# The last two expert pairs' rows added by gated one-hot products, loaded rows weighted by diagonal gate products in the same PSUM banks

### What is the reference?

```python
def hierarchical_moe(h, ...):
    ...
    weights = (g_w * e_w)                 # (256, 2): the two gates of each token
    order = jnp.argsort(expert); inv = jnp.argsort(order)
    xs = tok[order // TOP_K]              # 512 rows, sorted by expert
    hg = lax.ragged_dot(xs, w_gate, sizes)
    hu = lax.ragged_dot(xs, w_up, sizes)
    ys = lax.ragged_dot(jax.nn.silu(hg) * hu, w_down, sizes)
    ys = ys[inv].reshape(N, TOP_K, D)
    return jnp.einsum('nkd,nk->nd', ys, weights)

    y = hierarchical_moe(h, ...)
    x = x + ga2 * rmsnorm(y, ln2_post)    # out
```

### What does the change do?

Pair 14's scatter goes; its places in `spread` are filled with zeros ahead as pair 15's were. `prior_rows` is made for pair 14 as `last_rows` for pair 15, and `on_diagonal` holds four diagonal matrices of gates (two tiles, two choices). TensorE sums everything of a tile in two PSUM banks: pair 14 by `prior_rows` around the last turn, then the loaded rows by the diagonal matrices, and pair 15 by `last_rows`. ScalarE and VectorE read those banks in place of weighted rows in `yl`, and ScalarE squares by halves.

```diff
--- before.py
+++ after.py
@@ -78,7 +78,8 @@
 RESID_BANK = [(4, 5), (6, 7)]
 LOGIT_BANK, CONST_BANK = 2, 3
 ROW_GAIN1, ROW_GAIN5, ROW_GAIN2, ROW_SHIFT = range(4)
-LAST_BANK = [(1, 2), (0, 3)]
+SUM_BANK = [(0, 3), (4, 5)]
+AHEAD = (NPAIR - 2, NPAIR - 1)
 SORT_BANK = [0, 1, 2, 7, 3, 6, 4, 5]
 OPEN_BANK = [2, 3, 4, 5, 6, 7, 2, 3]
 HEADS = [0, 4, 1, 5, 2, 6, 3, 7]
@@ -395,7 +396,8 @@
         wrow_f, wskip = sb("wrow_f", [P, OVER], at=m), sb("wskip", [P, OVER], at=m)
         dest = sb("dest", [P, len(Y_ORDER)], U32, at=m)
         inv, skip = sb("inv", [P, len(Y_ORDER)], at=m), sb("skip", [P, len(Y_ORDER)], at=m)
-        ss = sb("ss", [P, 2], at=m)
+        ss = sb("ss", [P, 8], at=m)
+        matched = sb("matched", [P, 2], at=m)
         m = [htk_at, htk_at + 16 * D]
         sg, hu = sb("sg", [P, 256], at=m), sb("hu", [P, 256], at=m)
         hut = sb("hut", [P, 2, 2, P], at=m)
@@ -416,6 +418,8 @@
         xsl = over_tile("xsl", (xhi_at, 4 * KT * T), [P, 2, 2, KT, CAP])
         Yb = over_tile("Yb", (XN_at, 4 * KT * T), [P, 2, D])
         last_rows = over_tile("last_rows", (rs_at, 8 * T), [P, SLOTS])
+        on_diagonal = over_tile("on_diagonal", (wo_at + 4 * 8 * CW, 4 * 4 * P), [P, 2, 2, P])
+        prior_rows = over_tile("prior_rows", (wo0_at + 4 * 8 * CW, 4 * T2), [P, T2])
         Xtok = over_tile("Xtok", (XT_at, 4 * KT * T), [P, 2, D])
         xT = over_tile("xT", (XN_at, 4 * KT * T), [P, KT, T2])
         last_free = over_tile("last_free", (XN_at, 4 * KT * T), [P, 8 * CW])
@@ -1081,8 +1085,8 @@
                 kind, _, e = CHUNKS[n][0]
                 u = EXPERT_BUFFER[n - EXPERTS_AT]
                 sp.dma_start(ebuf[u], expert_rows(kind)[P * e:P * e + P, :]).then_inc(ebuf_sem[u], 16)
-            sp.wait_ge(s_scat[0], 16 * (len(Y_ORDER) // 2))
-            sp.wait_ge(s_scat[1], 16 * (len(Y_ORDER) // 2))
+            sp.wait_ge(s_scat[0], 16 * (len(Y_ORDER) // 2 - 1))
+            sp.wait_ge(s_scat[1], 16 * (len(Y_ORDER) // 2 + 1))
             for t in range(2):
                 for j in range(2):
                     r0 = T2 * j + P * t
@@ -1229,11 +1233,12 @@
             pool.wait_ge(s_dest.sem, s_dest.after(0))
             pool.wait_ge(s_w_used.sem, s_w_used.after(CHUNKS[EXPERTS_AT + ONCE[2]]))
             fill(Yb[:, 1, :], 0.0)
-            pool.indirect_dma_start(out=spread[0:SLOTS, :], out_offset=bass.IndirectOffsetOnAxis(ap=dest[:, NPAIR - 1:NPAIR], axis=0),
-                                    in_=Yb[:, 1, :], in_offset=None, bounds_check=SLOTS - 1,
-                                    oob_is_err=False).then_inc(s_scat[1], 16)
+            for p in AHEAD:
+                pool.indirect_dma_start(out=spread[0:SLOTS, :], out_offset=bass.IndirectOffsetOnAxis(ap=dest[:, p:p + 1], axis=0),
+                                        in_=Yb[:, 1, :], in_offset=None, bounds_check=SLOTS - 1,
+                                        oob_is_err=False).then_inc(s_scat[1], 16)
             for p in range(NPAIR):
-                if p >= 1:
+                if 1 <= p < NPAIR - 1:
                     return_rows(PAIRS[p - 1])
                 f, q, kind = phase_at(p)
                 if phase_at(p + 2)[0] is not None:
@@ -1678,7 +1683,7 @@
                 else:
                     act.wait_ge(s_w_used.sem, s_w_used.after(("dn", 0, ab[1]), 0))
                 if y:
-                    act.wait_ge(s_scat[y % 2], 16 * (y // 2 + y % 2))
+                    act.wait_ge(s_scat[y % 2], 16 * (y // 2 + 2 * (y % 2)))
                 act.activation(Yb[:, y % 2, 0:512], ps[4 + 2 * (y % 2)][:, :], ACT.Copy).then_inc(s_y_left.sem, s_y_left.event(y))
 
             take_a(1)
@@ -1718,18 +1723,16 @@
                 if phase_at(p + 1)[2] == "ga":
                     take_over_a(phase_at(p + 1)[1])
             for t in range(2):
-                act.wait_ge(s_yl[t], 32)
-                act.wait_ge(s_tail_dve.sem, s_tail_dve.after("gates"))
-                act.activation(yl[:, t, 0, :], yl[:, t, 0, :], ACT.Copy, scale=rt[:, t, 107:108]).then_inc(s_tail_act.sem, s_tail_act.event("tail_a", t))
-            for t in range(2):
-                act.wait_ge(s_tail_dve.sem, s_tail_dve.after("tail_z", t, 1))
-                if t:
-                    act.wait_ge(s_tail_act.sem, s_tail_act.after("tail_sq", 0))
-                act.activation(junk[:, :], yl[:, t, 1, :], ACT.Square, accum_out=ss[:, t:t + 1]).then_inc(s_tail_act.sem, s_tail_act.event("tail_sq", t))
-                act.wait_ge(s_tail_act.sem, s_tail_act.after("tail_sq", t))
-                act.activation(ss[:, t:t + 1], ss[:, t:t + 1], ACT.Ln, bias=epst[:, 0:1], scale=1.0 / D).then_inc(s_tail_act.sem, s_tail_act.event("tail_ln", t))
+                act.wait_ge(s_resid.sem, s_resid.after("last", t, 0))
+                act.activation(junk[:, 0:512], ps[SUM_BANK[t][0]][:, :], ACT.Square, accum_out=ss[:, 4 * t:4 * t + 1]).then_inc(s_tail_act.sem, s_tail_act.event("tail_sq", t, 0))
+                act.wait_ge(s_tail_act.sem, s_tail_act.after("tail_sq", t, 0))
+                act.activation(ss[:, 4 * t + 2:4 * t + 3], ss[:, 4 * t:4 * t + 1], ACT.Identity, bias=epst[:, 0:1], scale=1.0 / D).then_inc(s_tail_act.sem, s_tail_act.event("tail_eps", t))
+                act.wait_ge(s_tail_dve.sem, s_tail_dve.after("tail_g", t, 1))
+                act.activation(junk[:, 512:1024], ps[SUM_BANK[t][1]][:, :], ACT.Square, accum_out=ss[:, 4 * t + 1:4 * t + 2]).then_inc(s_tail_act.sem, s_tail_act.event("tail_sq", t, 1))
+                act.wait_ge(s_tail_act.sem, s_tail_act.after("tail_sq", t, 1))
+                act.activation(ss[:, 4 * t + 1:4 * t + 2], ss[:, 4 * t + 1:4 * t + 2], ACT.Ln, bias=ss[:, 4 * t + 2:4 * t + 3], scale=1.0 / D).then_inc(s_tail_act.sem, s_tail_act.event("tail_ln", t))
                 act.wait_ge(s_tail_act.sem, s_tail_act.after("tail_ln", t))
-                act.activation(ss[:, t:t + 1], ss[:, t:t + 1], ACT.Exp, scale=-0.5).then_inc(s_tail_act.sem, s_tail_act.event("tail_rt", t))
+                act.activation(ss[:, 4 * t + 3:4 * t + 4], ss[:, 4 * t + 1:4 * t + 2], ACT.Exp, scale=-0.5).then_inc(s_tail_act.sem, s_tail_act.event("tail_rt", t))
 
 
         @block.vector
@@ -2520,13 +2523,8 @@
                 y = Y_ORDER.index(ab)
                 dve.wait_ge(s_w_used.sem, s_w_used.after(("dn", 0, ab[1]), 0))
                 if y:
-                    dve.wait_ge(s_scat[y % 2], 16 * (y // 2 + y % 2))
+                    dve.wait_ge(s_scat[y % 2], 16 * (y // 2 + 2 * (y % 2)))
                 dve.tensor_copy(Yb[:, y % 2, 512:1024], ps[5 + 2 * (y % 2)][:, :]).then_inc(s_y_right.sem, s_y_right.event(y))
-
-            def sum_rows(t):
-
-                dve.wait_ge(s_tail_act.sem, s_tail_act.after("tail_a", t))
-                dve.scalar_tensor_tensor(yl[:, t, 1, :], yl[:, t, 1, :], R(t, 108, 109), yl[:, t, 0, :], ALU.mult, ALU.add).then_inc(s_tail_dve.sem, s_tail_dve.event("tail_y", t))
 
             def overflow():
 
@@ -2574,30 +2572,29 @@
                 if p == 0:
                     dve.wait_ge(s_moe_sums.sem, s_moe_sums.after("inverted"))
                     row_of(0, ps[7][0:CAP, 0:NEXP:2], ps[7][CAP:P, 1:NEXP:2], slice(0, NEXP // 2))
-                    r(dve.tensor_scalar(last_rows[:, :], iota[:, :], 1.0, inv[:, NPAIR - 1:NPAIR], ALU.add, ALU.is_equal))
+                    r(dve.tensor_scalar(matched[:, :], inv[:, AHEAD[0]:AHEAD[1] + 1], -1.0, None, ALU.add))
                     overflow()
                 if p == 1:
                     gates()
                 if p == 2:
                     dve.wait_ge(s_moe_sums.sem, s_moe_sums.after("gates"))
-                    r(dve.tensor_tensor(last_rows[:, :], last_rows[:, :], ps[3][:, :], ALU.mult))
-                    dve.tensor_tensor(last_rows[:, 0:T2], last_rows[:, 0:T2], last_rows[:, T2:2 * T2], ALU.add).then_inc(s_tail_dve.sem, s_tail_dve.event("last_rows"))
+                    for n, first in ((1, last_rows), (0, prior_rows)):
+                        dve.scalar_tensor_tensor(first[:, 0:T2], iota[:, 0:T2], matched[:, n:n + 1], ps[3][:, 0:T2], ALU.is_equal, ALU.mult)
+                        r(dve.scalar_tensor_tensor(last_rows[:, T2:2 * T2], iota[:, T2:2 * T2], matched[:, n:n + 1], ps[3][:, T2:2 * T2], ALU.is_equal, ALU.mult))
+                        r(dve.tensor_tensor(first[:, 0:T2], first[:, 0:T2], last_rows[:, T2:2 * T2], ALU.add))
+                    for t in range(2):
+                        for j in range(2):
+                            dve.tensor_scalar(on_diagonal[:, t, j, :], ident[:, :], R(t, 107 + j, 108 + j), None, ALU.mult)
+                    dve.memset(ss[:, :], 0.0).then_inc(s_tail_dve.sem, s_tail_dve.event("last_rows"))
                 if phase_at(p + 1)[2] == "ga":
                     take_over_b(phase_at(p + 1)[1])
-            def add_last(t):
-
-                dve.wait_ge(s_tail_dve.sem, s_tail_dve.after("tail_y", t))
-                for h in range(2):
-                    dve.wait_ge(s_resid.sem, s_resid.after("last", t, h))
```

(73 more changed lines are left out.)

### Where does the old version spend its time?

How to read it: one execution, slowest core, us unless ns; L and a number is a source line. 1 busy time by engine, 2 the same in 40 slices (tenths; PEclk the granted TensorE clock), 3 DMA queues, 4 the chain that set the end, 5 groups by cost and what they waited for, 6 DMA issues and landing times.

```text
span 1089.5 us, 20788 instructions
## 1 busy us (share of the span) xinstructions
PE 1060.6 (97%) x8464; PEld 917.4 (84%) x8464; DVE 688.6 (63%) x1304; ACT 521.7 (48%) x915; POOL 101.5 (9%) x169
## 2 busy tenths in 40 slices
PE   8999999999999999999999999999999999999994
PEld 6888999999999888889999999998899755555552
DVE  5685788888855667598888975778555621111114
ACT  4544666656544545485666554575463211111113
POOL 5010000000000000010000003000100022221210
PEclk9999999999999999999999999999998999999998
DMA  9664575777645455467687555744249699999994
GB/s 275 218 222 161 158 232 157 210 219 228 200 161 183 155 184 183 137 195 209 185 243 213 178 174 175 211 155 117 78 157 421 253 413 417 414 416 415 414 409 172
DMA packets 201919, 253.76 MB, mean 233 GB/s; under 512 B 21968, under 2 KB 181265, under 8 KB 189537
## 3 DMA queue, kind: packets, MB, share of 16 engines
q1 hardware_dynamic: 187406, 223.65, 60.5%
q0 software_dynamic: 14000, 28.63, 7.7%
q10 hardware_dynamic: 419, 0.16, 0.1%
HBM read 274.39 MB, written 11.55 MB: 262 GB/s over the span
## 4 chain that ended last, share of the span: by engine, by line
PE 84%; DVE 6%; ACT 4%; issue 2%; SPq 2%; DMA 2%; DVEq 0%; ACTq 0%; POOLq 0%
PE ps L925 18%; PE ps L926 17%; PE ps L927 17%; PE ps L3100 13%; PE ps L3113 6%; DVE wlo L879 1%; PE ps L818 1%; ACT whi L859 1%; PE ps L2664 1%; SPq L1071 1%; PE ps L3088 1%; DMA yl<-spread 1%; ACT xhi L884 1%; PE ps L3143 1%; PE ps L3045 1%
## 5 line engine op out<-in xcount | busy, mean ns | idle before, releaser
L925 PE MATMUL ps<-xhi,whi 128*128 128x272 f32 (+2 forms) x1312 | 386.1, 294 | 7.4 <-DVE xlo L894 3.0
L926 PE MATMUL ps<-xlo,whi 128*128 128x272 f32 (+2 forms) x1312 | 375.2, 286 | 0.0
L927 PE MATMUL ps<-xhi,wlo 128*128 128x272 f32 (+2 forms) x1312 | 374.1, 285 | 0.0
L879 DVE TENSOR_TENSOR wlo<-raw,whi 128x2048 fp32r<-128x2048 f32 (+1 forms) x112 | 252.1, 2253 | 96.1 <-ACT whi L859 95.8
L859 ACT ACTIVATE whi<-raw 128x2048 fp32r<-128x2048 f32 (+1 forms) x112 | 210.8, 1883 | 174.9 <-PE ps L927 174.5
L925 PEld LDWEIGHTS ps<-xhi,whi 128*128 128x128 f32 x1312 | 247.1, 188 | 16.4 <-issue 12.4
L926 PEld LDWEIGHTS ps<-xlo,whi 128*128 128x128 f32 x1312 | 247.1, 188 | 1.1 <-issue 0.5
L927 PEld LDWEIGHTS ps<-xhi,wlo 128*128 128x128 f32 x1312 | 246.9, 188 | 0.0
L925 PE MATMUL ps<-hhi,whi 128*128 128x272 f32 (+2 forms) x384 | 110.5, 288 | 0.0
L926 PE MATMUL ps<-hlo,whi 128*128 128x272 f32 (+2 forms) x384 | 109.3, 285 | 0.0
L927 PE MATMUL ps<-hhi,wlo 128*128 128x272 f32 (+2 forms) x384 | 109.0, 284 | 0.0
(11 more groups left out here) (527 smaller groups left out, 1772.4 us busy)
## 6 DMA issues: line engine op xcount, KB each, us to landing
raw<-in_w_up SPq DMA_DIRECT2D x88, 512.0 KB, 5.2
raw<-in_w_in SPq DMA_DIRECT2D x32, 1024.0 KB, 5.5
ada<-in_w_ada POOLq DMA_DIRECT2D x48, 512.0 KB, 5.2
raw<-in_w_down SPq DMA_DIRECT2D x16, 896.0 KB, 4.6
raw<-in_w_exp_gate SPq DMA_DIRECT2D x10, 1024.0 KB, 12.8
raw<-in_w_exp_up SPq DMA_DIRECT2D x10, 1024.0 KB, 16.2
raw<-in_w_exp_down SPq DMA_DIRECT2D x10, 1024.0 KB, 12.3
raw<-in_w_out SPq DMA_DIRECT2D x8, 1024.0 KB, 4.9
```

Of the source, the lines that this page charges most:

```text
L879: dve.tensor_tensor(wlo[SLOT[n]][:, 0:nk, :], raw[n % RAW][:, 0:nk, :], whi[SLOT[n]][:, 0:nk, :].bitcast(F32), ALU.subtract).then_inc(s_w_ ...
L925: pe.matmul(dst, ah, bh, start=first, stop=False, **kw)
L926: pe.matmul(dst, ah, bl, start=False, stop=False, **kw)
L927: return pe.matmul(dst, al, bh, start=False, stop=last, **kw)
```

### How fast was the old version?

| what | value |
|---|---|
| time, median of 3 runs (lowest to highest) | 1091.56 us (1090.29 to 1092.31) |
| span of the profiled execution, its only time on the page | 1089.5 us |
| TensorE busy (share of the span), mean granted clock | 1060.6 us (97%), 0.991 |
| VectorE, ScalarE, GpSimd busy | 688.6, 521.7, 101.5 us |
| chain that ended last: TensorE, VectorE, ScalarE, DMA | 84%, 6%, 4%, 2% |
| end of the last pair's up product on TensorE | about 1067.8 us |
| last load of an up weight (1 MB), issue to landing | 24.6 us median; TensorE waited 0.15 us for it at 1064.29 |
| after a tile's square, ScalarE: accumulator read, logarithm, exponential | 0.19, 0.29, 0.20 us |
| an output store of 256 KB, issue to landing | 2.0 us median |

### Did it help?

The kernel needs nearly the same time, 0.31% more.

The changed kernel takes 1094.88 us (median of 6 runs, 1092.57 to 1096.29), the kernel before 1091.64 us in the same measurement (6 runs). The ratio is 1.0031, 95% interval 1.0019 to 1.0044: slower by 2.1 to 4.8 us.

A forecast was written before the change was run, and what follows sets the result against it. The prediction took TensorE to end last: the last operation moves from 1087.1 to 1089.1 us, 2.0 us more, plus about 0.2 us for the additional blank scatter. It forecast 1093.8 us, between 1091.8 and 1095.3.

The forecast's parts named there:

- the scatter of pair 14 and the reload behind it leave the path: End of the kernel: the last scatter becomes the overflow pair's, so the loads end by about 1074 us, before 1078.20.
- this brings little: End of the kernel before: the loads bound it by only about a microsecond over TensorE, 1078.20 us against 1077.2.
- twelve products cost 10.3 us on TensorE: After the last up product: 12 products of 128x128 by 512, four for pair 14 and eight diagonal, 0.86 us each.
- TensorE's gaps swallow 1.4 us of it: After the last up product: TensorE's idle gaps of 0.94 and 0.47 us absorb 1.4 us of the added products.
- TensorE ends at 1085.4 us: End of TensorE's work: moves from 1077.2 us, less a 0.4 us wait for VectorE, to about 1085.4.
- the 0.4 us: Inside the last products of the kernel before: a wait for VectorE, 0.4 us, taken off TensorE's end.
- the tail behind TensorE is 3.7 us: After TensorE's last product: gain product, square, accumulator read, logarithm, exponential and closing operations, with handoffs 3.7 us.
- the second blank scatter costs 0.2 us: The additional blank scatter, in a stage where DMA is busy throughout: about 0.2 us more.
- 2.0 and 0.2: Whole kernel: last operation at 1089.1 us instead of 1087.1, 2.0 us more, and about 0.2 us for the blank scatter.

### Why was the prediction right, and which of its terms were off?

The main cause of the outcome is the eight products with diagonal matrices, which made TensorE the engine that ends last. With them taken out, the loaded rows weighted on ScalarE and VectorE again and everything else of the change left in, the kernel took 1091.21 us, as before (1091.53, ratio 1.0003, 95% interval 0.9990 to 1.0015); with half of them it took 1090.67 us; with them alone, and pair 14 scattered as before, 1093.47 us; the full change took 1094.88 us. The prediction had said 1093.8 us, slower, and for this reason. Point by point:

- That the scatter of pair 14 and the reload behind it leave the path: right. In the trace after, TensorE waits for no DMA at the end, and DMA's share of the chain falls from 2% to 0%.
- That this brings little, since TensorE is done only about a microsecond before the loads: right in size, but what stood there was VectorE. With the scatter off the path and the loaded rows weighted on ScalarE and VectorE as before, only 0.5 us was won in the trace from the first wide product of the experts to the last VectorE operation (235.91 us against 236.37), and 0.8 us from the start of the last up product. TensorE was done at 1077.75 us there, and VectorE ended the kernel at 1084.94, busy one operation after the other.
- That twelve products cost 10.3 us on TensorE, 0.86 each: right. In the trace after, groups of four behind others of their shape took 3.43 and 3.45 us, and with four diagonal products left out the time from the start of the last up product to the end was 3.43 us shorter. The FP8 and Floating Point Precision page of the Trainium skill, TensorE Precision Notes, says that a true float32 product takes four passes through the array, and the page TensorE: Matmul & The Clock Gate of the Trainium skill, Back-to-back issue gap, gives N/2.4 + 2.5 ns for one isolated product at full clock; four passes of 512 columns are 0.86 us by that, an estimate. The trace agrees with the 0.86: the end products of the kernel before left two records each, 0.43 us apart. How many passes a record holds it does not show.
- That TensorE's gaps swallow 1.4 us of it: right for the kernel as changed, where the gaps of 0.94 and 0.47 us around the last turn are gone.
- That TensorE ends at 1085.4 us in the time of the kernel before: too early. This is 21.1 us from the start of the last up product, and it took 21.6. The prediction's own terms (TensorE's end before, 1077.2, and 10.3 for the products, less 1.4 for the gaps and 0.4 for a wait) add up to 1085.7. And the 0.4 us, a wait for VectorE inside the last products of the kernel before, weren't there to win. What idled there was the weight load, which overlaps the products, in the line below; the eight records of the products took 3.73 us, and eight without such a wait took 3.70 and 3.60 in the changed kernel. Without this term the sum makes it 21.8.

```profile
1074.36 0.30 PEld L3236 LDWEIGHTS ps<-Yb,last_rows 128*128 128x128 f32 x2 [0.59 <-DVE Yb L2524]
```

- That the tail behind TensorE is 3.7 us: it was 3.4 (1087.17 to 1090.61).
- That the second blank scatter costs 0.2 us in a stage where DMA is busy throughout: no run shows it. The stage from the first wide product to the start of the last up product took 213.53 us after and 213.59 before, and 213.28 to 213.94 in three further kernels with the second blank scatter. It is also the one term for which there was no row to size it by.

Added up, the trace shows 2.2 us from the expert stage on, where the sum had said 2.0 and 0.2. That both come to 2.2 is partly luck: TensorE's row was set 0.5 us too short, the tail 0.3 us too long, and 0.2 us were added for the scatter. The measured difference is 3.2 us by the medians, 2.1 to 4.8 by the interval, which holds 2.2. The profiled executions differ by another 1.3 us ahead of everything that was changed: TensorE's granted clock between 827 and 843 us was 0.57 after and 0.68 before, and 0.68 to 0.82 in the four kernels with parts of the change taken out, whose first wide products start between 849.0 and 850.5 us (852.0 after, 850.7 before). Three of those kernels share the changed kernel's code up to the tail, so that code doesn't set it by itself. The changed kernel's profiled execution took 1094.79 us, close to its median, so these 1.3 us may stand in the median too. Whether some of the 1 us between 2.2 and 3.2 is more than chance stays open.

### What carries over to other kernels?

Before moving work from ScalarE and VectorE to TensorE, add up what TensorE has left to do after its last input, at the price of a product that the trace shows (here 0.86 us for 128x128 by 512 in float32); scaling rows by a diagonal matrix costs as much as any other product of that shape (3.45 us for four, the one-hot products 3.43). A load taken off the chain is worth only the distance to the chain right behind it, here 0.5 to 0.8 us; look there at every engine that still has work behind the load, for here it was VectorE and not TensorE. Work in a gap is cheaper than work behind it: without the eight diagonal products, which had no gap to go into, the kernel took 3.7 us less by the medians, and without the four products around the last turn 1.0 us less, which isn't clear of nothing.

### What was not expected of the hardware?

- The last weights landed later where the rows scattered by the experts were reloaded earlier. From issue to landing the last down weight took 22.7 us in the kernel before and 22.1 with the diagonal products alone; in both the reload of 2 MB is issued after it has landed. In the four kernels without pair 14's scatter, where the reload went out earlier, it took 23.7 to 24.4 us. In the kernel without pair 14's products that was enough to make TensorE wait; the answer of its trace for the two last down weights is below, and the smallest figure is the last one's (the chain has it in flight for 23.96 us). That the reload is the cause was not isolated.

```profile
DMA to landing us min/median/max: 24.0/26.1/28.2
```

- Idling of TensorE can cost more than the time it lasts. In the profiled execution of the kernel without pair 14's products the granted clock was 0.53 for 3.6 us, after 2.4 us with 0.48 us of work in them, and the last down product took 1.7 us longer; with 1.4 us of idling in the same place, in the kernel before, it stayed at 1.00. The page TensorE: Matmul & The Clock Gate of the Trainium skill, What's actually happening, states that the clock is at one of two levels, 1.2 or 2.4 GHz. The trace agrees: the down product's weight loads started 0.85 us apart in that stretch, and 0.43 apart in the kernel before.
